# The last segment of an MLP's second product formed by seven half-size products

**Trace summary.** One profiled execution on the slowest core, in us unless ns is written; L12 is line 12 of the kernel. 1 busy time (PEld: TensorE's weight loads), 2 busy tenths in 40 slices (PEclk: granted clock), 3 DMA queues, 4 the chain that ended last, 5 costly groups with the idle time before them and its releaser, 6 DMA issues.

```text
span 1432.5 us, 17397 instructions
## 1 busy us (share of the span) xinstructions
PE 1421.0 (99%) x7066; PEld 1156.6 (81%) x7066; DVE 771.7 (54%) x1326; ACT 617.5 (43%) x1013; POOL 82.8 (6%) x69
## 2 busy tenths in 40 slices
PE   9999999999999999999999999999999999999998
PEld 8867778887888888886777788887779888888886
DVE  6577857855243364465355244573355645656545
ACT  4455541225234343355346324453343654535342
POOL 0000000022120001000000110000000101001000
PEclk9999999999999999999999999999999999999999
DMA  6210223222322244541110424253123995768511
GB/s 202 64 46 32 74 89 117 89 88 75 102 65 82 70 145 150 176 132 45 31 59 30 162 88 147 90 176 103 59 89 127 244 239 139 197 172 184 168 74 59
DMA packets 127938, 160.42 MB, mean 112 GB/s; under 512 B 7365, under 2 KB 98754, under 8 KB 127603
## 3 DMA queue, kind: packets, MB, share of 16 engines
q1 hardware_dynamic: 117088, 133.51, 29.0%
q0 software_dynamic: 10624, 25.73, 8.3%
q10 hardware_dynamic: 146, 0.07, 0.0%
HBM read 155.06 MB, written 4.24 MB: 111 GB/s over the span
## 4 chain that ended last, share of the span: by engine, by line
PE 98%; DVE 1%; ACT 1%; issue 0%; DMA 0%; DVEq 0%; ACTq 0%
PE dense L809 24%; PE dense L811 24%; PE dense L810 24%; PE score L955 4%; PE score L972 3%; PE turned L972 3%; PE turned L955 2%; PE turned L965 1%; PE score L965 1%; PE score L809 1%; PE score L811 1%; PE score L810 1%; PE turned L811 1%; PE turned L809 1%; PE turned L810 1%; PE score L1126 1%
## 5 line engine op out<-in xcount | busy, mean ns | idle before, releaser
L809 PE MATMUL dense<-hidden_high,weight_high 128*128 128x512 f32 (+1 forms) x840 | 327.1, 389 | 0.0
L811 PE MATMUL dense<-hidden_high,weight_low 128*128 128x512 f32 (+1 forms) x840 | 320.7, 382 | 0.0
L810 PE MATMUL dense<-hidden_low,weight_high 128*128 128x512 f32 (+1 forms) x840 | 320.4, 381 | 0.0
L1495 ACT ACTIVATE weight_high<-raw 128x1024 fp32r<-128x1024 f32 (+5 forms) x178 | 211.9, 1227 | 218.5 <-PE dense L811 194.0
L2014 DVE TENSOR_TENSOR weight_low<-raw,weight_high 128x2048 fp32r<-128x2048 f32 (+2 forms) x78 | 158.9, 2046 | 192.5 <-ACT weight_high L1495 192.4
L811 PEld LDWEIGHTS dense<-hidden_high,weight_low 128*128 128x128 f32 x840 | 157.9, 188 | 30.8
L810 PEld LDWEIGHTS dense<-hidden_low,weight_high 128*128 128x128 f32 x840 | 158.2, 188 | 29.2 <-issue 0.5
L809 PEld LDWEIGHTS dense<-hidden_high,weight_high 128*128 128x128 f32 x840 | 158.1, 188 | 29.0 <-issue 0.5
L2009 DVE TENSOR_TENSOR weight_low<-raw,weight_high 128x1024 fp32r<-128x1024 f32 (+1 forms) x98 | 104.3, 1113 | 91.6 <-ACT weight_high L1495 91.6
L809 PE MATMUL dense<-weight_high,hidden_high 128*128 128x256 f32 (+1 forms) x288 | 82.0, 285 | 0.1
L811 PE MATMUL dense<-weight_high,hidden_low 128*128 128x256 f32 (+1 forms) x288 | 81.2, 282 | 0.0
(11 more groups left out here) (379 smaller groups left out, 2501.0 us busy)
## 6 DMA issues: line engine op xcount, KB each, us to landing
raw<-in_w_in SPq DMA_DIRECT2D x33, 1024.0 KB, 5.3
raw<-in_mlp_w SPq DMA_DIRECT2D x23, 1024.0 KB, 5.6
raw<-in_w_branch SPq DMA_DIRECT2D x12, 1024.0 KB, 5.3
down_raw<-in_mlp_w SPq DMA_DIRECT2D x12, 1024.0 KB, 6.1
raw<-in_mlp_w POOLq DMA_DIRECT2D x9, 1024.0 KB, 8.6
raw<-in_nsa_cmp_w SPq DMA_DIRECT2D x8, 1024.0 KB, 5.4
raw<-in_cross_wkv SPq DMA_DIRECT2D x8, 1024.0 KB, 5.2
down_raw<-in_mlp_w POOLq DMA_DIRECT2D x6, 1024.0 KB, 12.1
```

The lines of the kernel that those rows point to most:

```text
L809: pe.matmul(out_ap, ah, bh, start=first, stop=False)
L810: pe.matmul(out_ap, ah, bl, start=False, stop=False)
L811: return pe.matmul(out_ap, al, bh, start=False, stop=last)
L1495: return nc.scalar.activation(dst, src, ACT.Copy, scale=scale)
```

**Old kernel.**

| what | before |
|---|---|
| time, median of 3 | 1434.44 us |
| the profiled execution's own time / its span | 1434.28 / 1432.5 us |
| TensorE busy over the span | 1421.0 us (99%) |
| VectorE / ScalarE busy over the span | 771.7 / 617.5 us |
| TensorE busy in 1400 to 1432 us | 26.12 us, granted clock 0.95 |
| DMA share, 1300 to 1320 / 1360 to 1380 us | 0.88 / 0.00 |
| last "up" product ends (start of the issue that it releases) | 1382.30 us |
| reload of the residual (2048 KB), issue to landing | 8.3 us |

**Computes.**

```python
h = rmsnorm(x, g[NORM_PRE_MLP])
x = x + rmsnorm(jnp.square(jax.nn.relu(h @ mlp_w1[l])) @ mlp_w2[l], g[NORM_POST_MLP])
```

**Change tried.** The last segment too is done by the seven forms. Their results no longer have sums of their own: VectorE adds each, directly and by common terms (`sums[3]` holds forms 0 and 3), into the four corners, and the row ends are interleaved with that: rows 0 and 1 are complete after form 4, rows 2 and 3 after form 6, whose two row tiles are signalled one by one. The buffers of the fourth and fifth form are swapped in all segments, so that the last adding transfer is issued a form earlier; the last gain row is loaded ahead of it.

```diff
-            if g < SEGMENTS - 1:
-                for i in range(FORMS):
-                    slab(("form", g, i), [])
-        for n in range(2):
-            for kk in range(2):
-                row_slab(("down", n, kk), rows("mlp_w2"), n, kk, 8 * (SEGMENTS - 1))
+            for i in range(FORMS):
+                slab(("form", g, i), [])
...
-            for i, place in enumerate((spareRaw[0], upRaw[0], spareRaw[0], spareRaw[2], upRaw[1], spareRaw[1], upRaw[1])):
+            for i, place in enumerate((spareRaw[0], upRaw[0], spareRaw[0], upRaw[1], spareRaw[2], spareRaw[1], upRaw[1])):
...
-            return sums[((1, 3), (6, 5))[t // 2][n]][:, t % 2, :]
+            return sums[((1, 4), (6, 5))[t // 2][n]][:, t % 2, :]
...
-                    for i, j in ((2, 0), (3, 2), (5, 1)):
+                    for i, j in ((2, 0), (4, 2), (5, 1)):
                         split_done(("form", g - 1, i))
-                        if last:
-                            load_down(j, quarter_loaded[j])
-                        else:
-                            load_quarter(spareRaw[j], g, *((0, 0), (0, 1), (1, 1))[j], quarter_loaded[j])
+                        load_quarter(spareRaw[j], g, *((0, 0), (0, 1), (1, 1))[j], quarter_loaded[j])
...
...
-                mm = rows_tile(slab_at["down", n, kk], ("down",), n, t, up, 4 * kk, kk == 0, kk == 1)
-                if kk or t == NT - 1:
-                    mm.then_inc(product_ready, 1)
-
-            for kk in range(2):
-                for t in range(NT):
-                    down_tile(0, kk, t)
-            for t, kk in ((0, 0), (1, 0), (0, 1), (1, 1), (2, 0), (2, 1), (3, 0), (3, 1)):
-                down_tile(1, kk, t)
...
+            SUMMED = FORMS * (SEGMENTS - 2)
+
+            def corner_square(n, t, count):
+
+                act.wait_ge(form_taken, SUMMED + count)
+                row_square(2, n, t, corner(n, t))
 
             for g in range(SEGMENTS):
                 last = g == SEGMENTS - 1
...
                     if u % 4 != 3:
                         high(slab_at["up", u] + 2)
                     up_square(u)
-                    if last:
-                        act.wait_ge(up_squared, u + 1)
-                        copy(h1H[:, 2 * (u % 4):2 * (u % 4) + 2, :], h1[:, u % 2, :, :]).then_inc(up_high, 1)
-                    else:
-                        up_split(u)
+                    up_split(u)
                 if last:
-                    continue
+                    nc.scalar.activation(spare, eps, ACT.Sqrt)
                 for i in range(FORMS):
                     high(slab_at["form", g, i] + 2)
-                    if g == 0:
+                    if g == 0 or last and i == 0:
                         ready(("form", g, i))
-                        copy(sums[i][:, :, :], form_pair(g, i)).then_inc(form_copied, 1)
-            nc.scalar.activation(spare, eps, ACT.Sqrt)
-            for n in range(2):
...
+                        if last:
+                            act.wait_ge(sums_joined, 2)
+                        copy(sums[3 if last else i][:, :, :], form_pair(g, i)).then_inc(form_copied, 1)
+                    if last and i == 1:
+                        for t in range(2):
+                            corner_square(0, t, 2)
+            for t in range(2):
+                corner_square(1, t, 5)
+            for t in range(2):
+                row_root(2, t)
+            for t in range(2, NT):
+                corner_square(1, t, 7)
+            for t in range(2, NT):
+                corner_square(0, t, 6 + t)
+                row_root(2, t)
...
+                last = g == SEGMENTS - 1
                 for u in range(4 * g, 4 * g + 4):
                     low(slab_at["up", u] + 2)
                     up_sums(u)
                     up_low(u)
+                    if last:
+                        for n in range(*((0, 2), (2, 4), (4, 6), (6, 7))[u % 4]):
+                            join(n)
+                if last:
+                    continue
                 for i in range(FORMS):
                     low(slab_at["form", g, i] + 2)
                     if g:
                         form_sum(g, i)
-            for u in range(4 * SEGMENTS - 4, 4 * SEGMENTS):
-                low(slab_at["up", u] + 2)
-                last_up_low(u)
-                for n in range(*((0, 2), (2, 4), (4, 6), (6, 7))[u % 4]):
-                    join(n)
+
+            SUMMED = FORMS * (SEGMENTS - 2)
+
+            def last_form(i):
+
+                low(slab_at["form", SEGMENTS - 1, i] + 2)
+                dve.wait_ge(product_ready, ready_at["form", SEGMENTS - 1, i])
+
+            def add_form(i, k, op=ALU.add):
+
+                d = sums[k][:, :, :]
+                return V.tensor_tensor(d, d, form_pair(SEGMENTS - 1, i), op)
+
+            def scale_last(t):
+
+                V.tensor_tensor(scaled[:, t, :], corner(1, t), gainPost[2][:, T:], ALU.mult).then_inc(last_scaled, 1)
+
+            def row_inverted(t):
+
+                dve.wait_ge(row_rooted[2], t + 1)
+                V.reciprocal(rowRstd[2][:, t:t + 1], rowRoot[2][:, t:t + 1]).then_inc(row_inverse, 1)
+                dve.wait_ge(row_inverse, t + 1)
+
+            def last_half(t):
+
+                dve.wait_ge(last_scaled, t + 1)
+                V.scalar_tensor_tensor(XA[:, t, T:], scaled[:, t, :], rowRstd[2][:, t:t + 1], XA[:, t, T:],
+                                       ALU.mult, ALU.add).then_inc(out_ready, 1)
+
+            def first_half(t):
+
+                dve.wait_ge(first_scaled, t + 1)
+                src = corner(0, t) if t < 2 else sums[2][:, t - 2, :]
+                V.scalar_tensor_tensor(XA[:, t, 0:T], src, rowRstd[2][:, t:t + 1], XA[:, t, 0:T],
+                                       ALU.mult, ALU.add).then_inc(out_ready, 1)
+
+            dve.wait_ge(sums_joined, 7)
+            last_form(0)
+            dve.wait_ge(form_copied, FORMS + 1)
+            add_form(0, 1).then_inc(form_taken, 1)
+            last_form(1)
+            dve.wait_ge(form_taken, SUMMED + 1)
+            add_form(1, 1).then_inc(form_taken, 1)
+            last_form(2)
+            link(add_form(2, 4))
+            add_form(2, 5).then_inc(form_taken, 1)
             dve.wait_ge(gains3_loaded, 16)
+            for t in range(2):
+                dve.wait_ge(row_squared[2], t + 1)
+                V.tensor_tensor(corner(0, t), corner(0, t), gainPost[2][:, 0:T], ALU.mult).then_inc(first_scaled, 1)
+            last_form(3)
+            dve.wait_ge(form_taken, SUMMED + 3)
+            u = sums[3][:, :, :]
+            V.tensor_tensor(u, form_pair(SEGMENTS - 1, 3), u, ALU.subtract).then_inc(form_taken, 1)
+            dve.wait_ge(form_taken, SUMMED + 4)
+            link(V.tensor_tensor(sums[4][:, :, :], sums[4][:, :, :], u, ALU.add))
+            last_form(4)
+            add_form(4, 4, ALU.subtract).then_inc(form_taken, 1)
+            dve.wait_ge(form_taken, SUMMED + 5)
+            for t in range(2):
+                scale_last(t)
+            for t in range(2):
+                row_sum(2, t)
             dve.wait_ge(x3_loaded, 16)
-            dve.wait_ge(sums_joined, 7)
...
+            for t in range(2):
+                row_inverted(t)
+                last_half(t)
+                first_half(t)
+            last_form(5)
+            add_form(5, 3).then_inc(form_taken, 1)
+            dve.wait_ge(form_taken, SUMMED + 6)
+            V.tensor_tensor(sums[5][:, :, :], sums[5][:, :, :], u, ALU.add).then_inc(form_taken, 1)
+            link(V.tensor_tensor(sums[6][:, :, :], sums[6][:, :, :], u, ALU.subtract))
+            dve.wait_ge(form_taken, SUMMED + 7)
+            for t in range(2, NT):
+                scale_last(t)
+
+            def last_corner(t):
+
+                dve.wait_ge(product_ready, ready_at["form", SEGMENTS - 1, FORMS - 1] + t - 3)
+                V.tensor_tensor(corner(0, t), form_pair(SEGMENTS - 1, FORMS - 1)[:, t - 2, :], corner(0, t), ALU.add).then_inc(form_taken, 1)
+                dve.wait_ge(form_taken, SUMMED + 6 + t)
+                V.tensor_tensor(sums[2][:, t - 2, :], corner(0, t), gainPost[2][:, 0:T], ALU.mult).then_inc(first_scaled, 1)
+
+            last_corner(2)
+            row_sum(2, 2)
+            row_inverted(2)
+            last_half(2)
+            last_corner(3)
+            first_half(2)
+            row_sum(2, 3)
+            row_inverted(3)
+            last_half(3)
+            first_half(3)
 
 
         @block.gpsimd
...
-            for g in range(SEGMENTS - 1):
+            for g in range(SEGMENTS):
                 pool.wait_ge(quarter_loaded[1], 16 * (g + 1))
                 add_quarter(spareRaw[1], g, 1, 1, quarter_added[1])
                 pool.wait_ge(up_loaded[1], 16 * (3 * g + 3))
...
                 add_quarter(spareRaw[0], g, 0, 1, quarter_added[0])
                 pool.wait_ge(quarter_added[2], 16 * (3 * g + 1))
                 add_quarter(upRaw[1], g, 1, 1, quarter_added[2])
```

(77 more changed lines are left out.)

**Effect.** New time over old: 1.0036, so close to no change.

The kernel after takes 1439.13 us (median of 8 runs, 1438.13 to 1443.53) against 1434.39 us (8 runs, 1434.13 to 1434.53) before: 1.0036 times as long, interval 1.0027 to 1.0045. That is slower beyond the interval. It also spreads over 5.4 us where the kernel before spreads over 0.4. The profiled execution is the slowest of the eight, 1443.53 us with a span of 1441.7, so its trace shows the losses larger than the median run has them.

A forecast was written before the change was run, and what follows sets the result against it. TensorE was taken to bound the kernel up to its last product, with VectorE's chain behind it ending 2.8 us later than before: 1434.44 + 2.8 = 1437.2 us, range 1434.8 to 1439.2.

The forecast's parts named there:

- 5.4 us earlier: Last segment: 168 matmuls (38.1 us) instead of 192 (43.5 us), so TensorE should finish about 5.4 us before 1426.4 us.
- the last product's slab: Last segment: the slab of the last of seven products is ready about 1.5 us before its need; TensorE hardly waits.
- The walk along VectorE's queue: Last segment: VectorE's work listed stage by stage; from the third product on it exceeds the 5.44 us of a product.
- The stage behind the fifth product: Last segment, VectorE: 2.3 + 1.24 us, two scalings, the wait for two squares and the root, four residual halves: about 10 us.
- row 2's corner: End of the last segment: VectorE reaches it about 5.5 us after TensorE ended, after three updates and two scalings.
- 7.1 us: VectorE's ends of the last two rows: add, square, root, two halves, with row 3's add and scaling between; 7.1 us in all.
- 1420.5 + 5.5 + 7.1: TensorE's end near 1420.5 us, VectorE's lag of 5.5, two rows' ends of 7.1; the prediction wrote 1432.8 us.
- The term for VectorE, 2.8 us: End of the kernel: VectorE's last half row ends near 1432.8 us against 1430.0 before, 2.8 us later.
- the swap costs nothing if the adding transfers land in time: Segments before the last: swapping two forms' buffers costs nothing, if the adding transfers land in time.

**Why the prediction was right in its direction and too small.**

I had forecast 1437.2 us, 2.8 us slower, in a range up to 1439.2, because VectorE's additions would outlast the matmuls saved. The kernel came out slower by 0.36%. The median of its eight runs, 1439.13 us, is at the upper end of the range; their mean, 1439.54 us, and the ratio, which goes by the means, put it 0.3 to 0.4 us beyond. The direction and the mechanism were right; the size was short by about 2 us, because two effects stood in the sum at nothing: transfers that land late by the swap of two buffers, and transfers that land late by the reload of the residual.

**The main cause: VectorE's chain in the last segment.** Seven half-size products spare TensorE 24 matmuls, and it did finish 5.5 us earlier (1420.84 instead of 1426.36 us, in the kernel with the old buffer order in the first three segments). But VectorE must add the products into the corners, most of them into several, between the low parts of the next slabs and the row ends. In the kernel with every late transfer removed it ended 11.2 us behind TensorE instead of 3.7. That this chain sets the end was shown by leaving out two of its updates, of 1.22 us each: the time fell by 2.39 us, from 1437.87 to 1435.48. So the microseconds that TensorE won are all spent, and with no transfer late the kernel is still 1.85 us slower than before (1436.0 against 1434.15 us). Up to about 1 us of these 1.85 may be ScalarE's: it splits the fifth slab behind two squares, and VectorE stood idle for 2.35 us before it. That is an estimate from the trace, and another order was not tried. What makes VectorE's chain start late comes on top, and the largest part of the measured 4.74 us is of that kind: 2.4 us for the reload of the residual.

**Right: TensorE's saving, and where it goes.** "5.4 us earlier" was measured as 5.5, and TensorE did not wait in the last segment once no transfer was late; the last product's slab was ready about 1 us before its need, where I had 1.5. The walk along VectorE's queue was somewhat too long. The stage behind the fifth product (a slab, an update, two scalings, the root, four residual halves), which I had at about 10 us, took 8.4 (1411.43 to 1419.81). VectorE turned to the sixth product 4.8 us after it was ready (near 1415.0 us, one product of 5.44 us before TensorE's end at 1420.44), where I had some 6. It came to row 2's corner 4.2 us behind TensorE instead of 5.5. The "7.1 us" for the ends of the last two rows were measured as 7.0 (1424.66 to 1431.64). My own terms, 1420.5 + 5.5 + 7.1, give 1433.1 us and not the 1432.8 that I wrote, and 5.4 us before 1426.4 is 1421.0 and not 1420.5; neither changes the picture. The term for VectorE, 2.8 us, was about 1 us too large, and by luck this covered a third of what was missed elsewhere. The durations taken from the trace held: 1.22 us for 1024 columns and 0.69 for 512. The Trainium skill, "VectorE: DVE Perf Modes", section on the TRN2 errata, has the form (N + 151)/0.96 ns for an fp32 tensor-tensor operation, which works out to 1224 and 691 ns, and the trace agrees.

**Wrong: "the swap costs nothing if the adding transfers land in time".** They do not always. In segment 1 the fourth product's slab now waits for the second adding transfer into one buffer. Before the swap that transfer was needed about 5 us later, and nothing waited. In the slowest execution ScalarE got it 5 us late, TensorE stood idle for 2.42 us, then ran a stretch of matmuls at half clock, and 4.3 us were gone. The swap alone, on the kernel before, took 1434.05 to 1441.52 us, median 1436.13; undone in the first three segments of an otherwise equal kernel it gave back 0.99 us (1436.99 to 1436.0). The trace of before had the answer: the transfer is issued at 1138.36 us and takes 12.0, so it lands near 1150.4, 2.8 us before its use at 1153.24; in the new order ScalarE is free for it at 1148.2. In three traces TensorE's first matmul on that slab comes 2.47 us behind the start of ScalarE's split, and before the change it stood at 1152.99 us: so the transfer has to land by about 1150.5, and a landing near 1150.4 has almost nothing to spare. The step "if they land in time" should have been a term with a price.

**Missed: the residual's reload beside the adding transfers.** Before, the last segment had no adding transfer, so nothing waited behind the 2 MB reload at its start. Now two of them run near it. The first landed 17 us after its issue, and VectorE's chain started late by it. With the reload behind the third product the time fell from 1438.72 to 1437.87 us and the delay moved to the last slab; behind the last adding transfer no slab was late, and the time was 1436.0. Each compared with the kernel before as run beside it, 4.25 us over before became 1.85: the overlap cost 2.4 us.

Step by step from the changed kernel, the losses are 0.5 us for the swap in segments 1 to 3 (4.74 us over before became 4.25), 2.4 for the reload and 1.85 for the rest; that these add up to the 4.74 measured is so by construction. The swap's part is the least certain: it was 0.5 us here, 0.99 us with the reload out of the way and 1.66 us on the kernel before, since it changes between executions. How the gain row's load, which was moved ahead of the last adding transfer, bears on the late transfers was not tried by itself.

**What to carry to other kernels.**

Before trading matmuls for additions, walk the other engine's queue through the last stage. In the middle of the kernel VectorE had slack and TensorE did not wait for its additions; at the end it has none, and of 2.44 us of its work left out 2.39 came off the time. Look in that walk also at the third engine's queue, where a split can stand behind work that is not urgent. When an order of buffers is changed, compare each transfer's landing with its new need, with its worst landing and not its median, and ask what other large transfer is issued near it. Here the spread of the time told as much: it grew from 0.4 to 5.4 us with transfers just in time, and fell to 0.85 us when none was late.

**What the runs showed of the hardware that was not expected.**

A short idle time of TensorE cost more than itself: after 2.42 us idle, matmuls of 512 columns started 0.43 us apart from 1156.9 to 1160.2 us and then came back to 0.23, with a granted clock of 0.69 between 1155 and 1160 us, and 1.7 us were lost on top of the wait.

Adding transfers of 1 MB issued by GpSimd took very different times, and a large load issued just behind them was shown to be one reason. With a plain 2 MB load and a gain row's load about 2.5 us behind it, it landed 17 us after its issue; with a plain 1 MB load 0.9 us behind, after 13.9 us (whether that load was the reason was not tried); seven of them in the kernel before had a median of 8.6 us. With the 2 MB load behind the third product, the next adding transfer landed 14.1 us after its issue at 1398.04 us; with the 2 MB load held back until that transfer had landed, it took 8.1 us.
